# Sample values multiplied inside the mixing stage, and key conversions gathered in the last third of the prompt stage

**Profile.** One profiled execution on the slowest core, in us unless ns is written; L12 is line 12 of the kernel. 1 busy time (PEld: TensorE's weight loads), 2 busy tenths in 40 slices (PEclk: granted clock), 3 DMA queues, 4 the chain that ended last, 5 costly groups with the idle time before them and its releaser, 6 DMA issues. The chain is left out here.

```text
span 1411.0 us, 24879 instructions; the slowest of 8 cores (1386.6 to 1411.0 us)
## 1 busy us (share of the span) xinstructions
PE 1123.4 (80%) x7386; PEld 570.0 (40%) x7386; DVE 676.6 (48%) x1373; ACT 586.2 (42%) x1178; POOL 451.3 (32%) x699
## 2 busy tenths in 40 slices
PE   2889585778785753496969695299999999999996
PEld 1556352334343423243434343144444444444443
DVE  0356343677674311034343434156666666626555
ACT  1466241556565421125252525255555555521111
POOL 2434255677654201116161616312223121000000
PEclk9899798899996885698989897699999999999998
DMA  9996999999942989833030201445656433024331
GB/s 146 134 175 148 128 174 169 115 127 112 120 80 50 200 179 182 175 77 120 1 120 1 98 0 61 54 46 71 75 76 72 50 38 39 26 91 132 107 120 60
DMA packets 195524, 139.19 MB, mean 99 GB/s; under 512 B 110742, under 2 KB 171394, under 8 KB 195330
## 3 DMA queue, kind: packets, MB, share of 16 engines
q0 software_dynamic: 111120, 64.70, 35.4%
q1 hardware_dynamic: 84274, 72.91, 22.2%
HBM read 153.15 MB, written 40.16 MB: 137 GB/s over the span
## 5 line engine op out<-in xcount | busy, mean ns | idle before, releaser
L1581 PE MATMUL psum<-arena 128*128 128x512 bf16 (+1 forms) x1760 | 316.4, 343 | 0.1
L637 PE MATMUL psum<-arena 128*128 128x512 bf16 (+3 forms) x952 | 217.1, 367 | 22.6 <-ACT arena L777 16.6
L1581 PEld LDWEIGHTS psum<-arena 128*128 128x128 bf16 x1760 | 148.6, 98 | 167.9 <-issue 2.9
L1598 PE MATMUL psum<-arena 128*128 128x512 bf16 (+1 forms) x748 | 162.0, 379 | 4.3 <-DVE arena L1678 3.3
L637 PEld LDWEIGHTS psum<-arena 128*128 128x128 bf16 (+1 forms) x952 | 97.0, 118 | 93.1 <-issue 49.9
L1690 DVE SCALAR_TENSOR_TENSOR arena<-arena 128x512 f32<-128x512 f32 x88 | 66.1, 752 | 128.5 <-ACT arena L1653 120.8
L856 DVE TENSOR_REDUCE arena<-psum 128x2 f32<-128x512 f32 (+1 forms) x160 | 90.4, 607 | 70.7 <-PE psum L687 48.5
L729 ACT ACTIVATE arena<-psum,arena 128x256 bf16<-128x256 f32 (+1 forms) x320 | 116.8, 460 | 13.9 <-DVE arena L856 13.9
L1404 DVE TENSOR_TENSOR arena<-psum,arena 128x512 f32<-128x512 f32 (+1 forms) x80 | 44.2, 594 | 145.1 <-PE psum L1324 108.4
L1598 PEld LDWEIGHTS psum<-arena 128*128 128x128 bf16 (+1 forms) x748 | 73.5, 99 | 91.9 <-issue 5.1
L1645 ACT COPY arena<-psum 128x512 f32<-128x512 f32 x88 | 51.6, 587 | 123.8 <-PE psum L1581 97.8
(11 more groups left out here) (195 smaller groups left out, 1564.5 us busy)
## 6 DMA issues: line engine op xcount, KB each, us to landing
arena<-wup POOLq DMA_DIRECT2D x44, 256.0 KB, 5.1
arena<-xp SPq DMA_DIRECT2D x16, 512.0 KB, 4.0
h_scr<-arena POOLq DMA_DIRECT2D x16, 512.0 KB, 3.0
arena<-h_scr SPq DMA_DIRECT2D x16, 512.0 KB, 4.4
y_p<-arena SPq DMA_DIRECT2D x16, 512.0 KB, 2.9
cb_k<-cb POOLq DMA_DIRECT2D x24, 256.0 KB, 6.2
arena<-cb POOLq DMA_DIRECT2D x24, 256.0 KB, 20.9
arena<-cb_k SPq DMA_DIRECT2D x24, 256.0 KB, 11.2
```

The source lines that it names most:

```text
L637: ins = pe.matmul(bank(pc["i"] % 2, pc["n"], 0, 0, pc["ntok"]), pc["x"](kc), pc["W"][:, kc, pc["c0"]:pc["c0"] + pc["n"]], start=(kc == 0), ...
L1581: ins = pe.matmul(bank(2 * (c % 4) + part, TT_), wu[j % 3][:, kc, part * 128:(part + 1) * 128], hTv[:, kc, t0:t0 + TT_], start=(kc == 0), ...
L1598: ins = pe.matmul(bank(b0 + hf, 512, 0, 0, n), gT[:, j, s0:s0 + n], Wd[:, j, hf * 512:(hf + 1) * 512], start=(j == 0), stop=(j == NJ - 1))
```

**Starting point.**

| | us |
|---|---|
| median of 3 runs | 1411.24 (1406.98 to 1505.28) |
| the profiled execution's own time | 1412.5 |
| span of its slowest core (core 1) | 1411.0 |
| spans of the 8 cores | 1386.6 to 1411.0 |
| busy: TensorE, VectorE, ScalarE, GpSimd | 1123.4, 676.6, 586.2, 451.3 |
| TensorE busy between 500 and 580 us of the span | 28.82 of 80 |

**Computes.**

```python
def _sample_mixer(x, cache_a, caches_b, w_in, sink_a, w_br_a, w_br_b, w_o):
    ...
    p = _sink_softmax(jnp.where(mask, s, NEG), _sink_logits(sink_a))
    oa = jnp.einsum('nkgqs,nskd->nqkgd', p.astype(v_all.dtype), v_all).reshape(n, t, A_Q)
    ...
        p, lse = _softmax_lse(jnp.where(kp >= 0, s, NEG))
        outs.append(jnp.einsum('nhqj,nqjhd->nqhd', p.astype(v_all.dtype), v_all[:, idx]))
    ...
    return _merge(oa, ob, ga, gb, w_br_a, w_br_b, w_o), kv_a, kv_b

def _merge(oa, ob, ga, gb, w_br_a, w_br_b, w_o):
    m = jax.nn.sigmoid(ga) * (oa @ w_br_a) + jax.nn.sigmoid(gb) * (ob @ w_br_b)
    return m @ w_o
```

**Modification.** The products of the samples' attention weights with their values move from the sample stage into the mixing stage: one sample after each 128 prompt rows, 4 in each of the first four tiles, their results copied out once a tile. All values are now loaded straight from the float32 caches by GpSimd's queue into a ring of four buffers: the first four samples in the sample stage, the other 12 in the mixing stage. The conversions of values are dropped, and the 24 of keys are issued at steps 48 to 71 of the prompt stage. The mask and the sinks are loaded in the prompt stage. The weights of the mixing stage have a semaphore for each part, waited for by TensorE at their first use, and the end of the sample stage no longer waits for them. The rings for the residual rows (6 to 4) and the normalised bfloat16 rows (3 to 2) are shortened. The core of the diff, long:

```diff
-    K.kv_scr = {nm: [nc.dram_tensor("%s_%s" % (nm, w), [NS, 128, 4, 256], BF16).ap() for w in ("k", "v")] for nm in ("cb2", "cb3")}
-    K.v_a = nc.dram_tensor("ca_v", [NS, 128, 128], BF16).ap()
-    K.v_0 = nc.dram_tensor("cb1_v", [NS, 128, 256], BF16).ap()
-    K.n_cast = 8
+    K.kv_scr = {nm: [nc.dram_tensor("%s_%s" % (nm, w), [NS, 128, 4, 256], BF16).ap() for w in ("k",)] for nm in ("cb2", "cb3")}
...
+    K.smb = A.alloc([1, 768], BF16)
+    K.sinkr = A.alloc([1, 4], F32)
...
-            casts = [("cb2", n, 0) for n in range(8, NS)] + [("cb3", n, 0) for n in range(NS)] + [(nm, n, 1) for n in range(K.n_cast, NS) for nm in ("cb2", "cb3")]
-            NCAST = len(casts) + 2
+            casts = [("cb2", n, 0) for n in range(8, NS)] + [("cb3", n, 0) for n in range(NS)]
+            NCAST = len(casts)
 
             def cast_next(x):
-                if x < 2:
-                    src, dst = (I["ca"][:, :, 128:256], K.v_a) if x == 0 else (I["cb1"][:, :, 256:512], K.v_0)
-                    pool.dma_start(out=dst, in_=src).then_inc(d_kv, 16)
-                    return
-                nm, n, v = casts[x - 2]
+                nm, n, v = casts[x]
                 pool.dma_start(out=K.kv_scr[nm][v][n], in_=I[nm][n].rearrange("(m r) c -> m r c", r=4 if nm == "cb2" else 16)[:, 0:4, 256 * v:256 * v + 256]).then_inc(d_kv, 16)
 
...
+                    pool.dma_start(out=K.smb[:, 0, :], in_=I["smb"][:, :]).then_inc(d_pre, 16)
+                    pool.dma_start(out=K.sinkr[:, 0, :], in_=I["sinkr"][:, :]).then_inc(d_pre, 16)
...
-                if 24 <= s <= STEP_N:
-                    cast_next(s - 24)
-                elif s > STEP_N + 10 and s - 34 < NCAST:
-                    cast_next(s - 34)
+                if s > STEP_N + 10 and s - STEP_N - 11 < NCAST:
+                    cast_next(s - STEP_N - 11)
...
+    Vr = K.Vr = [A.alloc([19, 128], BF16) for _ in range(4)]
+    A.at(K.OFF_P)
...
+    def load_values(pool, n):
+        dst = Vr[n % 4]
+        pool.dma_start(out=dst[:, 0, :], in_=I["ca"][n, :, 128:256]).then_inc(K.d_vr[n % 4], 16)
+        pool.dma_start(out=dst[:, 1:3, :].rearrange("p a b -> p (a b)"), in_=I["cb1"][n, :, 256:512]).then_inc(K.d_vr[n % 4], 16)
+        for gi, (src, r_) in enumerate(((I["cb2"], 4), (I["cb3"], 16))):
+            pool.dma_start(out=dst[:, 3 + 8 * gi:11 + 8 * gi, :].rearrange("p (a b) c -> p a (b c)", b=2),
+                           in_=src[n].rearrange("(m r) c -> m r c", r=r_)[:, 0:4, 256:512]).then_inc(K.d_vr[n % 4], 16)
+
...
-            for i in range(8, 24):
+            for i in range(8, 2 * NS):
                 load_k(i)
-            sp.dma_start(out=VA[:, :, :], in_=K.v_a.rearrange("n m c -> m n c")).then_inc(d_va, 16)
-            sp.dma_start(out=V0[:, :, :], in_=K.v_0.rearrange("n m c -> m n c")).then_inc(d_v0, 16)
-
-            def load_v(n):
-                if n < K.n_cast:
-                    return
-                if n >= VR:
-                    sp.wait_ge(p_pv, n - VR + 1)
-                for gi, nm in enumerate(("cb2", "cb3")):
-                    sp.dma_start(out=Vd[n % VR][:, gi, :, :], in_=K.kv_scr[nm][1][n]).then_inc(d_vd[n % VR], 16)
-
-            for i in range(24, 2 * NS):
-                load_k(i)
-                if i % 2:
-                    load_v((i - 25) // 2)
-            for n in range(4, NS):
-                load_v(n)
 
...
-            pool.dma_start(out=smb[:, 0, :], in_=I["smb"][:, :]).then_inc(d_m, 16)
-            for n in range(K.n_cast):
-                if n >= VR:
-                    pool.wait_ge(p_pv, n - VR + 1)
-                for gi, (src, r_) in enumerate(((I["cb2"], 4), (I["cb3"], 16))):
-                    pool.dma_start(out=Vd[n % VR][:, gi, :, :], in_=src[n].rearrange("(m r) c -> m r c", r=r_)[:, 0:4, 256:512]).then_inc(d_vw[n % VR], 16)
+            for q in range(KR):
+                pool.wait_ge(d_kd[q], 16)
+            for n in range(4):
+                load_values(pool, n)
             pool.wait_ge(p_sc, NU)
             wgv = I["wg"].rearrange("(kc p) n -> p kc n", p=128)
             wav = I["wbra"].rearrange("(kc p) n -> p kc n", p=128)
             wbv = I["wbrb"].rearrange("(kc p) n -> p kc n", p=128)
             for c2 in range(2):
                 for c4 in (c2, c2 + 2):
-                    pool.dma_start(out=Wg[:, :, c4 * 512:(c4 + 1) * 512], in_=wgv[:, :, c4 * 512:(c4 + 1) * 512]).then_inc(d_wm, 16)
-                pool.dma_start(out=Wbra[:, :, c2 * 512:(c2 + 1) * 512], in_=wav[:, :, c2 * 512:(c2 + 1) * 512]).then_inc(d_wm, 16)
-                pool.dma_start(out=Wbrb[:, :, c2 * 512:(c2 + 1) * 512], in_=wbv[:, :, c2 * 512:(c2 + 1) * 512]).then_inc(d_wm, 16)
-            pool.wait_ge(d_wm, 128)
+                    pool.dma_start(out=Wg[:, :, c4 * 512:(c4 + 1) * 512], in_=wgv[:, :, c4 * 512:(c4 + 1) * 512]).then_inc(K.d_wg[c4], 16)
+                pool.dma_start(out=Wbra[:, :, c2 * 512:(c2 + 1) * 512], in_=wav[:, :, c2 * 512:(c2 + 1) * 512]).then_inc(K.d_wbr[c2], 16)
+                pool.dma_start(out=Wbrb[:, :, c2 * 512:(c2 + 1) * 512], in_=wbv[:, :, c2 * 512:(c2 + 1) * 512]).then_inc(K.d_wbr[c2], 16)
...
-            for n in range(NS):
-                r0 = (n % 4) * 32 + (n // 4) * 8
-                same = range(0, K.n_cast) if n < K.n_cast else range(K.n_cast, NS)
-                pe.wait_ge((d_vw if n < K.n_cast else d_vd)[n % VR], 32 * sum(1 for k in same if k <= n and k % VR == n % VR))
-                for pc in range(4):
-                    pe.matmul(bank(1, 8, pc * 128 + r0), VA[:, n, :], PTa[:, 2 * pc, r0:r0 + 8],
-                              start=False, stop=True, skip_group_check=True)
-                for c in range(2):
-                    for s in range(9):
-                        v_ = V0[:, n, c * 128:(c + 1) * 128] if s == 0 else Vd[n % VR][:, (s - 1) // 4, (s - 1) % 4, c * 128:(c + 1) * 128]
-                        ins = pe.matmul(bank(0, 8, c * 128 + r0), v_, PTb[:, c * 12 + s, r0:r0 + 8],
-                                        start=False, stop=True, skip_group_check=True)
-                ins.then_inc(p_pv, 1)
...
-    xs6 = [A.alloc([1, D], F32) for _ in range(6)]
+    xs4 = [A.alloc([1, D], F32) for _ in range(4)]
...
-    hb3 = [A.alloc([1, D], BF16) for _ in range(3)]
+    hb2 = [A.alloc([1, D], BF16) for _ in range(2)]
...
+                for k_, q in enumerate(of_tile[ti]):
+                    if ti < 3:
+                        pool.wait_ge(p_pv, 4 * ti + k_ + 1)
+                        K.load_values(pool, 4 * (ti + 1) + k_)
...
+            def new_values():
+                for pc in range(4):
+                    pe.matmul(bank(7, 128, pc * 128), VS[0:64, 0, 0:128], PTa[0:64, 2 * pc + 1, :], start=(pc == 0), stop=True, skip_group_check=True)
+                for c in range(2):
+                    for g in range(3):
+                        pe.matmul(bank(6, 128, c * 128), VS[0:64, 0, 128 + g * 256 + c * 128:256 + g * 256 + c * 128], PTb[0:64, c * 12 + 9 + g, :],
+                                  start=(c == 0 and g == 0), stop=True, skip_group_check=True)
+
+            def values(n):
+                r0 = (n % 4) * 32 + (n // 4) * 8
+                v_ = Vr[n % 4]
+                pe.wait_ge(d_vr[n % 4], 64 * (n // 4 + 1))
+                for pc in range(4):
+                    pe.matmul(bank(7, 8, pc * 128 + r0), v_[:, 0, :], PTa[:, 2 * pc, r0:r0 + 8], start=False, stop=True, skip_group_check=True)
+                for c in range(2):
+                    for s in range(9):
+                        ins = pe.matmul(bank(6, 8, c * 128 + r0), v_[:, 1 + 2 * s + c, :], PTb[:, c * 12 + s, r0:r0 + 8],
+                                        start=False, stop=True, skip_group_check=True)
+                ins.then_inc(p_pv, 1)
+
...
+                    if f == 1 and 1 <= ti:
+                        pe.wait_ge(v_ev, ti)
+                        pe.wait_ge(a_ev, ti)
+                    if ti == 0:
+                        pe.wait_ge(d_wg[f // 4], 16)
+                        pe.wait_ge(d_wg[2 + f // 4], 16)
+                        pe.wait_ge(d_wbr[f // 4], 32)
...
+                    if ti < 4:
+                        if k_ == 0:
+                            pe.wait_ge(v_gt, 16 * (ti + 1))
+                            new_values()
+                        values(4 * ti + k_)
...
+                if ti < 4:
+                    act.wait_ge(p_pv, 4 * (ti + 1))
+                    for j in range(2):
+                        ins = act.copy(out=oaT[j * 64:j * 64 + 64, :, SEQ + 16 * ti:SEQ + 16 * ti + 16].rearrange("p c (g t) -> p c g t", t=4),
+                                       in_=bank(7, 512, 0, j * 64, j * 64 + 64).rearrange("p (c g k j t) -> p c g k j t", c=4, k=4, j=2, t=4)[:, :, :, ti, j, :])
+                    ins.then_inc(a_ev, 1)
...
+                if ti < 4:
+                    dve.wait_ge(p_pv, 4 * (ti + 1))
+                    for j in range(2):
```

(86 more changed lines are left out.)

**After the run.** New time over old: 0.9667, so faster.

The kernel took 1362.58 us (median of 4 runs, 1360.78 to 1428.62) against 1409.86 us of the kernel before in the same comparison; the ratio is 0.9667, with a 95% interval of 0.9639 to 0.9694. That is 47 us less. (The highest time on each side is a run in which one die had a lower clock; the ratio leaves such runs out.) The spans of the 8 cores are 1336.0 to 1360.4 us.

A forecast was written before the change was run, and what follows sets the result against it. Limits: nearly full DMA engines in the strided prompt part, transfers between scores and mixing. Terms: -18 strided, -10 keys, -20 mixing start, -4 mask, +8 added in mixing = -44 us, hence 1367 us, range 1335 to 1394.

The forecast's parts named there:

- the strided groups: Strided part of the prompt stage, DMA engines nearly full: taking 14 background conversions out gives 15 to 20 us back.
- the start of mixing: Between value products and mixing: mixing starts 25 us earlier, less some 5 us for the second half of weights and Wo.
- the wait for keys: Between scores and mixing: TensorE's 14.2 us wait for keys behind two value arrays; 10 us counted, as four samples' values compete.
- The other wait that the forecast placed there: Strided part of the prompt stage: TensorE waits for transposes, up to 11.0 us each, besides 16.1 us for output stores.
- stays as it is: Last third of the prompt stage: it keeps one conversion a step, so no change in time was expected.
- mixing needs only half of the weights: Start of mixing: only half the weights, 2.9 MB, must land first, so mixing starts about 18 us after 538.98.
- The forecast's own estimate of the transfers: Before mixing: half the weights take 22 us alone, about 30 us beside the residual rows, counted from the last score.
- The mask: Load for the mask, moved into the prompt stage: gives 4 us.
- Mixing: Mixing stage: 16 samples of 22 small products, about 10 us of TensorE, partly inside a 42.8 us wait, plus evictions: +8 us.
- The way to a slower kernel: Mixing: three later value-buffer refills hold up TensorE, 95 us against 44 gained, some 1460 us; chance 0.05 slower by over 2%.

**Why the prediction was right, and where it was not.**

The prediction was 1367 us in a range of 1335 to 1394; 1362.58 us was measured. The main cause: the change takes transfers out of stretches in which they set the end. The largest part are the 14 conversions that ran beside the strided groups and just behind them; put back in two runs, two in one and twelve in the other, they brought 12.3 us each, together 24.6 of the 25.7 us by which the kernel before was longer there. On the mean of the cores the prompt stage is 26.7 us shorter, the scores 13.6 us and the way from the last transposes to mixing 11.9 us, against 7.3 us more in mixing. That is why it is faster. But that the sum came so near (-44 forecast, about -48 on the mean of the cores) was luck in part, because terms missed in opposite directions: the start of mixing gained 8 us less than forecast, the rest of the prompt stage 8.5 us and the wait for keys 3.6 us more.

- **The strided groups: 15 to 20 us forecast, 19.7 us measured.** Right in size, and right in mechanism for the output stores. With the two conversions of small rows alone put back, that stretch grew by 12.2 us; with twelve key conversions alone put back, it grew by 6.9 us and the following one by 5.4. The stores of the prompt's rows landed in 2.9 us (median, core 1) in the kernel after, in 3.8 and 4.3 us in those two, and in 6.1 us before; the engines behind the staging ring wait for them, and TensorE's waits behind ScalarE there fell from 13.1 to 1.0 us on the mean of the cores. The other wait that the forecast placed there, for transposes and up to 11.0 us long, was misplaced: in the strided stretch transposes cost TensorE 2.8 us on the mean of the cores, and the long wait stands at the first scores of the group behind it, where it is as good as unchanged (10.99 us before, 10.54 us after, on core 1).
- **The step that the last third "stays as it is" failed.** From the last strided pair to the sample stage the kernel became 8.5 us shorter. It overlooked that the old conversions ran to step 37, steps 32 to 37 lying in what it took for untouched, which the run with twelve of them back priced at 5.4 us of the 6.0 us; the other 2.5 us fell in the last third, where the kernel before had four conversions more. Runs with the same prompt stage differ by up to 3.2 us in the first of these stretches and 1.5 us in the second, so the shares are rough. What was to be feared of the change, the key conversions gathered in the last third, cost little: with only twelve of the 24 there, the stretch took 113.1 against 115.1 us.
- **The wait for keys: 10 us forecast, 13.6 us measured.** The forecast put it down to the two value arrays ahead in the same queue. That is half of it. With the arrays alone back ahead of key block 24 the scores took 49.2 us, with as many large converting value loads as before but no arrays 48.3, with both 64.3, against 48.3 in the kernel after and 61.9 before. The arrays block the keys only while GpSimd's converting loads hold up the arrays themselves: they landed 21.3 and 30.0 us after issue with those loads beside them and 5.6 and 12.4 us with fewer of them, issued behind the arrays. The Trainium skill ("DMA: Bandwidth & Descriptors", section "SWDGE vs HWDGE vs iDMA") says that the queues of GpSimd and of SyncE are different ones in each transfer engine and that the engine goes round between them; the traces fit it, in that the two loads of SyncE's queue took 3.8 and 2.4 times as long to land beside GpSimd's loads.
- **The start of mixing: 25 us earlier, less 5 us for later weights, forecast; 11.9 us measured.** This is the step that failed: "mixing needs only half of the weights". TensorE's program does, but the border of the stage does not let it go. GpSimd stood 35.8 us at the border, with no wait in its program there, until the last weight had landed (about 524.0 us), and TensorE's first product came at 525.85, although its half had landed by 506.5. The wait for the weights that the change removed was a second one for the same event. With the second half of the weights issued behind the border alone, mixing began 13.4 us behind the last transposes and not 31.2, and the kernel took 1356.51 us; TensorE then waited 13.8 us at the fifth block for that half. The forecast's own estimate of the transfers was on the safe side: 30 us from the last score for the first half, while it landed 506.5 - 482.7 = 23.8 us behind it. The 11.9 us that were gained are the transfers of values, which no longer compete with the weights: the last weight landed 32.9 us after its issue and not 43.8 (mean of the cores). The value products themselves did not set the start of mixing before: on the slowest core they ended at 569.7 us, the last weight landed at 580.1 and mixing began at 582.49. With eight further value loads of 256 KB ahead of the weights in GpSimd's queue, mixing began 36.3 us behind the last transposes and not 31.2.
- **The mask: 4 us forecast, 4.0 us measured.** TensorE waited 5.1 us for its load on the slowest core of the kernel before, where that stretch took 7.0 us; on the mean of the cores it took 5.7 us, and 1.7 us in the kernel after.
- **Mixing: +8 us forecast, +7.3 us measured.** With 20 of the 22 small products of each sample left out, mixing took 305.3 us and not 311.0. TensorE's wait for ScalarE's normalised rows, 42.8 us before and 36.7 us after, was back at 40.6 us in that run (slowest cores). So 3.9 us of the products lay in that wait and 5.7 us came on top, together about the 10 us of TensorE that were forecast for all of them, partly hidden in that wait. The way to a slower kernel, the refills holding up TensorE, did not come about: no wait for values stands among its waits between 525 and 910 us.

**What to carry to other kernels.**

Background transfers cost nothing only where nothing else waits for the same transfer engines: a dozen conversions cost 12 us in and just behind the strided groups with their output stores, and 2 us in the last third, so look for a store, a ring or a transpose that waits before placing them. Before counting on a load that is waited for later, look whether a stage border stands between its issue and its use, and issue it behind the border or merge the stages; taking away the program's own wait is not enough. And when several transfers precede a critical one in a queue, price them with the neighbours that they will have, as the same array took five times longer to issue beside converting loads.

**What the runs showed that was not expected.**

- The stage border follows the last landing of what GpSimd has issued: by 1.8 us in the kernel after (524.0, 525.85), by 1.5 us with half of the weights (496.9, 498.44). In the kernel before, whose program waited for the weights as well, it was 2.4 us (580.1, 582.49).
- Two effects that were nothing when alone, 0.0 us for eight further value loads and 0.9 us for the two arrays, were 16.0 us together.
- After the wait at the border the first eight products took 3.57 us and the same eight 1.89 us in the second block: the granted clock was 0.50 from 490 to 525 us, which is the lower of the two levels (1.2 GHz), and TensorE had stood idle from 493 us on. The first two groups took 3.57 and 2.25 us against twice 1.89, so about 2 us more are lost behind such a wait; the first one of mixing took 3.57 us in the kernel before too.
